# Exchanging two seats of an expert loop, and a last layer norm whose middle tiles are scaled by ScalarE and stored by an adding DMA

## Chip, cores and metric

One core of a Trainium2 chip. The metric is the device time in microseconds (us) of one execution, the median of several. Everything is float32.

## What is computed

A decoder block over 1024 tokens of width 1024: a first layer norm, one input projection that feeds three token mixers, their gated sum through an output projection, a norm, then a mixture of 64 experts (8 per token, capped routing with slots) plus a shared expert plus a gated per-token embedding, and a last norm. What the change touches are the end of the expert sum and this last norm:

```
ffn = routed + shared
ple = sigmoid(h @ ple_w_g + ple_b_g) * (p @ ple_w_e)
out = layer_norm(alpha * h + ffn + ple, ln2_g, ln2_b)
layer_norm(x, g, b) = (x - mean) * rsqrt(var + 1e-5) * g + b
```

## The kernel before

The tokens lie as 8 tiles of 128 rows on the partitions (NT = 8, P = 128, D = 1024, HALF = 512). Five queues run side by side: SyncE issues nearly all loads and stores, TensorE multiplies, ScalarE and VectorE evict and combine, GpSimd issues the indirect DMAs. Their order is written out by hand and tied by semaphores; each `wait_ge` holds back all that stands behind it on its engine.

**The expert loop.** The experts are ranked on the chip by their number of tokens. `place_order()` (L81) gives the order in which ranks are worked, a "seat" r for each; `rank_rows` gives the number of rows of a rank, 216 down to 128. A seat with over 128 rows has a second piece. 63 seats are worked in this loop (NS = 63), the last block (rank 63 and what spills) in a loop of its own. The end of the order is now, seat: rows, 57: 152, 58: 128, 59: 152, 60: 128, 61: 152, 62: 128.

For each seat GpSimd gathers the tokens' rows in four quarters and their gates (L3387: 5 DMAs, 7 with a second piece), VectorE turns them (L3208), TensorE forms gate and up (L2660 for seats with two pieces, L2705 with one piece), ScalarE and VectorE form the hidden rows, for a one-piece seat TensorE turns these (L2712) and ScalarE copies them (L2878), TensorE forms the down product (L2668 for the first piece, L2683 for a second one of up to 32 rows), ScalarE and VectorE evict each half, scaled by the gate (L2845, L2847, L3264, L3270), and GpSimd adds the rows into `acc_scratch` in DRAM (L3403, `add_place`). TensorE's order is: turn seat r if it has one piece, gate and up of seat r + 1, down of seat r. With r = 61 the first rows of the spill block are turned too (L2717), and the turning of seat 62 comes between the first and the second piece of seat 61's down product. An add waits until all adds of earlier seats have landed (`x_out`); the two pieces of one seat don't wait for each other. GpSimd's order is: gather r, add r - 3.

**The spill loop.** After the last add GpSimd waits for all adds (`x_out`, L3451), reads the number of spill blocks (1 here), copies two columns of indices (L3456, L3457), waits for the block's output (`s_y`, L3459) and adds it (L3461). After its landing it raises `n_go`.

**The end.** SyncE then loads the 8 tiles of `acc_scratch` (L2457). The second half of the embedding term of tiles 6 and 7 (LATE = 6) is computed late: TensorE L2783 and L2785, ScalarE's sigmoid `late_gate` (L2894), VectorE's `late_sum` (product L3343, sum L3347). Statistics: tiles 0 and 1 on VectorE (ON_DVE = 2, L275 and L276), tiles 2 to 7 on ScalarE, one pass for the mean (L2907) and one for the squares (L2909). GpSimd forms rstd for pairs of tiles (L3480 or L3483, and a power, L3485). VectorE then does two operations per tile, (x - mean) * g (L3359, L3362) and * rstd + b (L3363), and SyncE stores each tile (L2461).

Of the kernel before, what the change touches and what calls it, by code (L numbers as in the profile page):

```python
# [10 lines left out]
ALU = mybir.AluOpType  # L11
ACT = mybir.ActivationFunctionType
AX = mybir.AxisListType

P = 128
# [65 lines left out]
def place_order():  # L81

    double = [r for r in range(NE - 1) if rank_rows(r) > P]
    single = [r for r in range(NE - 1) if rank_rows(r) == P]
    double = [r for i in range(len(double) // 2) for r in (double[i], double[-1 - i])]
    at = {r: (i + 0.5) / len(double) for i, r in enumerate(double)}
    at.update({r: i / (len(single) - 1) for i, r in enumerate(single)})
    return sorted(range(NE - 1), key=lambda r: (at[r], r)) + [NE - 1]
# [82 lines left out]
def build(nc, a, out):  # L171

    ctx = ExitStack()
    with ctx:
# [1936 lines left out]
        with nc.Block() as block:  # L2111
# [176 lines left out]
            ON_DVE = 2  # L2288
            n_junk = [carve(D, hT_at + (2 + i) * D) for i in range(2)]
# [63 lines left out]
            def _(sp):  # L2353
# [14 lines left out]
                sp.dma_start(sh_dn, a["sh_w_down"].rearrange("(f p) n -> p f n", p=P)).then_inc(f_w, 16)  # L2368

# [88 lines left out]
                ov = out[0].rearrange("(t p) d -> t p d", p=P)  # L2458
                for t in range(NT):
                    sp.wait_ge(n_out, t + 1)  # L2460
                    sp.dma_start(ov[t], acc[:, t, :]).then_inc(n_st, 16)  # L2461
                sp.wait_ge(n_st, 16 * NT)
# [326 lines left out]
            def _(act):  # L2789
# [105 lines left out]

                late_gate(0)
                for t in range(ON_DVE, NT):
                    i = t - ON_DVE
                    if t == LATE - 2:
                        late_gate(1)  # L2900
                    if t < LATE:
                        act.wait_ge(n_in[t], 16)
                    else:
                        act.wait_ge(f_pr, 2 * PU + 2 * (t - LATE) + 2)
                    if i:
                        act.wait_ge(n_sq, i)
                    nc.scalar.activation(n_junk[0], acc[:, t, :], ACT.Copy, scale=-1.0 / D, accum_out=n_neg[:, t:t + 1]).then_inc(n_mean, 1)  # L2907
                    act.wait_ge(n_mean, i + 1)
                    nc.scalar.activation(n_junk[1], acc[:, t, :], ACT.Square, bias=n_neg[:, t:t + 1],  # L2909
                                         accum_out=n_sum[:, t:t + 1]).then_inc(n_sq, 1)  # L2910

            @block.vector
            def _(v):
# [426 lines left out]
                def late_sum(i):  # L3340
                    v.wait_ge(f_em, 2 * PU + i + 1)
                    v.wait_ge(f_sg, KEPT + i + 1)
                    nc.vector.tensor_tensor(t_y[i], t_y[i], PS[:, 4 + i, :], ALU.mult).then_inc(f_pr, 1)  # L3343
                    v.wait_ge(n_in[LATE + i], 16)
                    v.wait_ge(f_pr, 2 * PU + 2 * i + 1)
                    dst = acc[:, LATE + i, HALF:D]
                    nc.vector.tensor_tensor(dst, dst, t_y[i], ALU.add).then_inc(f_pr, 1)  # L3347

                for t in range(ON_DVE):
                    v.wait_ge(n_in[t], 16)  # L3350
                    ln_stats(v, link, acc, n_stats, n_mv, t).then_inc(n_stat, 1)
                v.wait_ge(n_par, 32)
                for t in range(NT):
                    v.wait_ge(n_rstd, t // 2 * 2 + 2)
                    if t == ON_DVE:
                        late_sum(0)
                        late_sum(1)
                    if t < ON_DVE:
# [7 lines left out]
            def _(pool):  # L3366
# [84 lines left out]
                pool.wait_ge(x_out, 16 * chunks(NS))  # L3451
                n = n_spills(pool)
                with pool.Fori(0, n) as j:
# [4 lines left out]
                    pool.wait_ge(s_idx, 2 * j + 2)  # L3458
                    pool.wait_ge(s_y, 2 * j + 4)  # L3459
# [16 lines left out]
                for t in range(0, NT, 2):  # L3476
# [8 lines left out]
                    nc.gpsimd.tensor_tensor(pair_rs, pair_rs, nhalf[:, 0:2], ALU.pow).then_inc(n_rstd, 1)  # L3485

# [53 lines left out]
```

## Time and profile before

| | us |
|---|---|
| timed runs | 2323.99, 2320.51, 2314.73 (median 2320.51) |
| profiled execution | 2312.25 |
| its span | 2310.4 |
| busy TensorE, VectorE, GpSimd, ScalarE | 2254.1, 1164.8, 759.8, 465.5 |

The span is the time from the first to the last event that the profiler saw in one execution. An engine is busy while it runs instructions; weight loads of TensorE run beside its matmuls. A row of the timeline gives start, duration, engine, line, operation, output and input with their shapes, and in brackets how long the engine had been idle and who released it. The chain of waits is followed back from the last instruction.

### The profile page before, as it was taken

How to read it: one execution, taken by the hardware profiler on the slowest of the kernel's cores; microseconds unless marked ns; L12 is line 12 of the kernel's file. 1: busy time of each engine (PE TensorE's matmuls, PEld its weight loads, DVE VectorE, ACT ScalarE, POOL GpSimd, SP SyncE). 2: the span in 40 equal slices, each digit the busy share in tenths (PEclk: the TensorE clock that was granted, in tenths of full speed). 3: DMA queues.
4: the chain of work that ended last, by engine and by line, in shares of the span. 5: the costliest groups of instructions: out<-in, count | busy, mean ns of one | idle time of the engine just before them, and what ended most of it. 6: DMA issues, size and time to landing. Idle time of an engine off the chain costs nothing.

```text
span 2310.4 us, 26761 instructions
## 1 busy us (share of the span) xinstructions
PE 2254.1 (98%) x9630; PEld 1322.1 (57%) x9630; DVE 1164.8 (50%) x2026; ACT 465.5 (20%) x779; POOL 759.8 (33%) x757
## 2 busy tenths in 40 slices
PE   8999999999999999999999999999999999999995
PEld 4784554445795444444445477566666665665653
DVE  6633887887747445465673756323222232232325
ACT  3001115655341111101011100111111111111113
POOL 1000110003521000000000256576677676777652
PEclk9999999999999999999999999999999999999998
DMA  7212011112002021010604122899999999999985
GB/s 289 85 37 73 1 37 60 55 62 85 3 29 91 28 91 52 30 55 28 228 19 182 68 56 67 319 354 357 351 345 351 308 353 309 341 346 359 339 260 181
DMA packets 142566, 386.12 MB, mean 167 GB/s; under 512 B 22685, under 2 KB 51601, under 8 KB 141411
## 3 DMA queue, kind: packets, MB, share of 16 engines
q1 hardware_dynamic: 110242, 307.49, 36.1%
q0 software_dynamic: 31152, 70.09, 12.0%
q10 hardware_dynamic: 1040, 6.83, 0.7%
q8 instruction: 78, 1.28, 0.2%
q14 instruction: 54, 0.43, 0.1%
HBM read 328.86 MB, written 66.58 MB: 171 GB/s over the span
## 4 chain that ended last, share of the span: by engine, by line
PE 91%; DVE 4%; issue 2%; DMA 1%; ACT 1%; POOL 0%; another core or an unknown queue 0%; SPq 0%; POOLq 0%; DVEq 0%; ACTq 0%
PE banks L2660 13%; PE banks L1898 12%; PE banks L2668 10%; PE banks L2705 9%; PE banks L450 6%; PE banks L1910 6%; PE banks L1122 5%; PE banks L2502 4%; PE banks L2608 4%; PE banks L497 3%; PE banks L339 2%; PE banks L2487 2%; PE banks L1134 2%; PE banks L2596 1%; PE banks L2683 1%
## 5 line engine op out<-in xcount | busy, mean ns | idle before, releaser
L3387 POOL DMA_INDIRECT arena<-hp_scratch,arena x300 | 305.4, 1018 | 103.6 <-issue 93.9
L2660 PE MATMUL banks<-arena 128*128 128x136 f32 (+8 forms) x2240 | 319.5, 302 | 11.2 <-issue 10.9
L2660 PEld LDWEIGHTS banks<-arena 128*128 128x128 f32 x2240 | 309.9, 194 | 20.4 <-issue 20.1
L1898 PE MATMUL banks<-arena 128*128 128x512 f32 x672 | 290.5, 592 | 0.0
L2668 PE MATMUL banks<-arena 128*128 128x512 f32 (+1 forms) x528 | 237.5, 592 | 0.4 <-ACT arena L2845 0.3
L1898 PEld LDWEIGHTS banks<-arena 128*128 128x128 f32 x672 | 127.2, 189 | 160.1 <-issue 160.1
L2705 PE MATMUL banks<-arena 128*128 128x512 f32 x464 | 207.9, 600 | 4.7 <-DVE arena L3208 4.7
L3403 POOL DMA_INDIRECT acc_scratch<-arena x97 | 150.7, 1553 | 133.1 <-DVE arena L3281 46.7
L285 POOL TENSOR_SCALAR arena<-arena 128x1 f32<-128x1 f32 x16 | 4.9, 308 | 565.5 <-DVE arena L276 565.5
L3208 DVE STREAM_TRANSPOSE arena<-arena 128x1024 f32<-128x1024 f32 (+3 forms) x97 | 96.4, 1000 | 155.5 <-DMA arena<-gt_scratch,arena 145.9
L2668 PEld LDWEIGHTS banks<-arena 128*128 128x128 f32 (+1 forms) x528 | 97.1, 188 | 111.4 <-issue 110.0
L2705 PEld LDWEIGHTS banks<-arena 128*128 128x128 f32 x464 | 88.3, 191 | 120.7 <-issue 120.7
L1122 PE MATMUL banks<-arena 128*128 128x512 f32 x336 | 147.9, 594 | 0.3 <-DVE arena L1499 0.3
L1910 PE MATMUL banks<-arena 128*128 128x512 f32 x336 | 146.3, 592 | 0.0
L450 PE MATMUL banks<-arena 128*128 128x256 f32 (+1 forms) x560 | 145.1, 421 | 0.0
L3270 DVE TENSOR_SCALAR arena<-banks,arena 128x512 f32<-128x512 f32 (+4 forms) x75 | 56.3, 751 | 173.4 <-PE banks L2668 80.3
L2043 DVE TENSOR_TENSOR arena<-arena,banks 128x512 f32<-128x512 f32 x84 | 56.5, 687 | 162.6 <-PE banks L1898 162.6
L2845 ACT ACTIVATE arena<-banks,arena 128x512 f32<-128x512 f32 (+7 forms) x97 | 66.5, 685 | 352.4 <-DMA acc_scratch<-arena 158.2
L450 PEld LDWEIGHTS banks<-arena 128*128 128x128 f32 x560 | 105.9, 189 | 39.1 <-issue 26.8
L1122 PEld LDWEIGHTS banks<-arena 128*128 128x128 f32 x336 | 62.6, 189 | 83.6 <-issue 82.2
L1910 PEld LDWEIGHTS banks<-arena 128*128 128x128 f32 x336 | 63.5, 189 | 80.8 <-issue 80.8
L3387 POOL DMA_INDIRECT arena<-gt_scratch,arena x99 | 97.0, 980 | 30.2 <-issue 29.6
(478 smaller groups left out, 2986.6 us busy)
## 6 DMA issues: line engine op xcount, KB each, us to landing
arena<-in_exp_w_gu SPq DMA_DIRECT2D x64, 2048.0 KB, 11.6
arena<-in_exp_w_down SPq DMA_DIRECT2D x64, 1024.0 KB, 13.5
arena<-in_w_in SPq DMA_DIRECT2D x20, 1024.0 KB, 5.4
arena<-in_w_in SPq DMA_DIRECT2D x6, 2048.0 KB, 8.5
arena<-in_w_branch SPq DMA_DIRECT2D x12, 512.0 KB, 6.6
arena<-in_ple_w_g SPq DMA_DIRECT2D x3, 2048.0 KB
hp_scratch<-arena SPq DMA_DIRECT2D x10, 512.0 KB, 3.3
acc_scratch<-arena SPq DMA_DIRECT2D x10, 512.0 KB, 3.6
```

The costliest lines, as they stand in the source:

```text
L450: last = nc.tensor.matmul(PS[:, 4 + n % 4, 0:width], lhs(k), rhs(k), start=(k == 0), stop=(k == 3))
L1122: last = nc.tensor.matmul(PS[:, q_bank(n), :], w[:, k, :], tok[:, k, :], start=(k == 0), stop=(k == 3))
L1898: last = nc.tensor.matmul(PS[:, g % 4, :], lhs[:, k, :], rhs[:, k, :], start=(k == 0), stop=(k == 3))
L1910: last = nc.tensor.matmul(PS[:, 4 + g % 4, :], lhs[:, k, :], rhs[:, k, :], start=(k == 0), stop=(k == 1))
L2502: last = nc.tensor.matmul(PS[:, 4 + n % 4, :], x[:, k, :], w[:, k, :], start=(k == 0), stop=(k == 3))
L2608: last = nc.tensor.matmul(PS[:, (2, 3, 6, 7)[n % 4], 0:CQ], x[:, k, :], w[:, k, :], start=(k == 0), stop=(k == 3))
L2660: last = nc.tensor.matmul(PS[:, bank + part, f * n:(f + 1) * n], weights[:, k, part * FF + f * P:part * FF + (f + 1) * P], x[:, k, 0:n], s ...
L2668: last = nc.tensor.matmul(PS[0:n, bank + j, :], hid[:, f, lo:lo + n], weights[:, f, j * HALF:(j + 1) * HALF], start=(f == 0), stop=(f == 1))
L2705: last = nc.tensor.matmul(PS[:, pair(r), :], x[:, k, :], gu[r % RING][:, k, :], start=(k == 0), stop=(k == KD - 1))
L3208: nc.vector.transpose(x, src).then_inc(x_xt, 1)
L3387: nc.gpsimd.indirect_dma_start(out=rows[0:n, :], out_offset=None, in_=table, in_offset=bass.IndirectOffsetOnAxis(ap=at, axis=0), bounds_ch ...
L3403: nc.gpsimd.indirect_dma_start(out=acc_d, out_offset=bass.IndirectOffsetOnAxis(ap=slot_i[0:n, block:block + 1], axis=0), in_=rows[0:n, :], ...
```

## The change

1. The last two entries of the order before rank 62 are exchanged: seat 60 now has two pieces (152 rows) and seat 61 one (128).
2. The wait for all adds, `x_out`, moves from ahead of the spill loop into it, between the wait for the copied indices and the wait for the block's output.
3. Tiles 2, 3 and 4 (`SCALED`) of the last norm: SyncE writes the bias row ln2_b into their part of the output early on, behind the shared expert's weights. VectorE does only (x - mean) * g, no longer behind rstd; ScalarE multiplies by rstd (tile 2 between its tiles 6 and 7, tiles 3 and 4 behind tile 7); GpSimd stores them by a DMA that adds to the output, behind the last rstd. The other five tiles stay as they were.
4. VectorE's late products are split from the late sums: the first product goes ahead of the statistics of tile 0, the second between the two sums, and the wait for tile 2's rstd no longer stands ahead of them.

```diff
@@ place_order
-    return sorted(range(NE - 1), key=lambda r: (at[r], r)) + [NE - 1]
+    order = sorted(range(NE - 1), key=lambda r: (at[r], r))
+    order[-3], order[-2] = order[-2], order[-3]
+    return order + [NE - 1]
@@ names
+            SCALED = (2, 3, 4)
+            n_cen, n_scl, n_add = sem("n_centred"), sem("n_scaled"), sem("n_added")
+            N_PARAMS = 16 * (2 + len(SCALED))
@@ SyncE, behind the load of sh_w_down
+                ov = out[0].rearrange("(t p) d -> t p d", p=P)
+                for t in SCALED:
+                    sp.dma_start(ov[t], row("ln2_b", 0, D)).then_inc(n_par, 16)
@@ SyncE, the end
-                for t in range(NT):
-                    sp.wait_ge(n_out, t + 1)
+                for i, t in enumerate(t for t in range(NT) if t not in SCALED):
+                    sp.wait_ge(n_out, i + 1)
                     sp.dma_start(ov[t], acc[:, t, :]).then_inc(n_st, 16)
-                sp.wait_ge(n_st, 16 * NT)
+                sp.wait_ge(n_st, 16 * (NT - len(SCALED)))
+                sp.wait_ge(n_add, 16 * len(SCALED))
@@ ScalarE
+                def scaled(t):
+                    act.wait_ge(n_cen, SCALED.index(t) + 1)
+                    act.wait_ge(n_rstd, t // 2 * 2 + 2)
+                    nc.scalar.activation(acc[:, t, :], acc[:, t, :], ACT.Copy, scale=n_rs[:, t:t + 1]).then_inc(n_scl, 1)
@@ ScalarE, behind the squares of tile t
+                    if t == NT - 2:
+                        scaled(SCALED[0])
+                for t in SCALED[1:]:
+                    scaled(t)
@@ VectorE
-                def late_sum(i):
+                def late_product(i):
                     v.wait_ge(f_em, 2 * PU + i + 1)
                     v.wait_ge(f_sg, KEPT + i + 1)
                     nc.vector.tensor_tensor(t_y[i], t_y[i], PS[:, 4 + i, :], ALU.mult).then_inc(f_pr, 1)
+
+                def late_sum(i):
                     v.wait_ge(n_in[LATE + i], 16)
...
+                late_product(0)
                 for t in range(ON_DVE):
...
-                v.wait_ge(n_par, 32)
+                v.wait_ge(n_par, N_PARAMS)
                 for t in range(NT):
-                    v.wait_ge(n_rstd, t // 2 * 2 + 2)
                     if t == ON_DVE:
                         late_sum(0)
+                        late_product(1)
                         late_sum(1)
+                    if t in SCALED:
+                        v.wait_ge(n_sq, t - ON_DVE + 1)
+                        nc.vector.scalar_tensor_tensor(acc[:, t, :], acc[:, t, :], n_neg[:, t:t + 1], n_g, ALU.add, ALU.mult).then_inc(n_cen, 1)
+                        continue
+                    v.wait_ge(n_rstd, t // 2 * 2 + 2)
@@ GpSimd
-                pool.wait_ge(x_out, 16 * chunks(NS))
                 n = n_spills(pool)
                 with pool.Fori(0, n) as j:
...
                     pool.wait_ge(s_idx, 2 * j + 2)
+                    pool.wait_ge(x_out, 16 * chunks(NS))
                     pool.wait_ge(s_y, 2 * j + 4)
@@ GpSimd, behind the last rstd
+                pool.wait_ge(n_par, N_PARAMS)
+                ov = out[0].rearrange("(t p) d -> t p d", p=P)
+                for i, t in enumerate(SCALED):
+                    pool.wait_ge(n_scl, i + 1)
+                    nc.gpsimd.dma_start(ov[t], acc[:, t, :], accum_op=ALU.add).then_inc(n_add, 16)
```

## Rows read from the trace of the kernel before

**Rows 1.** The page, parts 1 and 4: totals, and the chain by engine.

```profile
PE 2254.1 (98%) x9630; PEld 1322.1 (57%) x9630; DVE 1164.8 (50%) x2026; ACT 465.5 (20%) x779; POOL 759.8 (33%) x757
...
PE 91%; DVE 4%; issue 2%; DMA 1%; ACT 1%; POOL 0%; another core or an unknown queue 0%; SPq 0%; POOLq 0%; DVEq 0%; ACTq 0%
```

**Rows 2.** Chain of waits, 2230 to 2311: start, us, what.

```profile
2255.22 3.86 DMA acc_scratch<-arena
...
2259.85 6.39 DMA acc_scratch<-arena
...
2268.60 6.12 DMA acc_scratch<-arena
...
2306.07 1.28 DVE arena L3363
```

**Rows 3.** Timeline around seat 62's down product and the spill output.

```profile
2249.76 0.38 PE L2712 MATMUL banks<-arena 128*128 128x128 f32 x2
...
2250.08 1.06 PE L2683 MATMUL banks<-arena 128*24 128x512 f32 x8
...
2250.46 1.50 ACT L2845 ACTIVATE arena<-banks,arena 128x512 f32<-128x512 f32 x2
...
2251.40 3.67 PE L2668 MATMUL banks<-arena 128*128 128x512 f32 x8 [0.27 <-ACT arena L2845]
...
2266.96 0.75 DVE L3332 TENSOR_SCALAR arena<-banks,arena 128x512 f32<-128x512 f32 x1 [3.06 <-PE banks L2668]
```

**Rows 4.** Timeline of GpSimd: seat 61's first add and the spill add.

```profile
2251.99 1.61 POOL L3403 DMA_INDIRECT acc_scratch<-arena  x1 [1.83 <-ACT arena L2845]
...
2268.60 1.58 POOL L3461 DMA_INDIRECT acc_scratch<-arena  x1 [0.86 <-POOL arena L3457]
```

**Rows 5.** The page's gathers, and the timeline of seat 60.

```profile
L3387 POOL DMA_INDIRECT arena<-hp_scratch,arena x300 | 305.4, 1018 | 103.6 <-issue 93.9
...
2208.45 1.25 DVE L3208 STREAM_TRANSPOSE arena<-arena 128x1024 f32<-128x1024 f32 x1 [1.59 <-DMA arena<-gt_scratch,arena]
...
2215.13 7.04 PE L2705 MATMUL banks<-arena 128*128 128x512 f32 x16
```

**Rows 6.** Timeline of SyncE's queue, 1140 to 1190.

```profile
1143.32 2.85 SPq L2368 DMA_DIRECT2D arena<-in_sh_w_down  x1
...
1186.03 2.47 SPq L2372 DMA_DIRECT2D hp_scratch<-arena  x2
```

**Rows 7.** Timeline of VectorE in the last norm.

```profile
2279.21 1.42 DVE L275 BATCH_NORM_STATS2 arena<-arena 128x6 f32<-128x512 f32 x2 [11.04 <-DMA arena<-acc_scratch]
...
2283.66 1.29 DVE L3359 SCALAR_TENSOR_TENSOR arena<-arena 128x1024 f32<-128x1024 f32 x1 [1.25 <-POOL arena L3485]
...
2287.50 1.28 DVE L3363 SCALAR_TENSOR_TENSOR arena<-arena 128x1024 f32<-128x1024 f32 x1
...
2289.37 0.69 DVE L3343 TENSOR_TENSOR arena<-arena,banks 128x512 f32<-128x512 f32 x1 [0.59 <-POOL arena L3485]
...
2292.17 1.28 DVE L3362 SCALAR_TENSOR_TENSOR arena<-arena 128x1024 f32<-128x1024 f32 x1
...
2294.69 1.28 DVE L3362 SCALAR_TENSOR_TENSOR arena<-arena 128x1024 f32<-128x1024 f32 x1
```

**Rows 8.** Timeline of ScalarE at the end.

```profile
2276.73 0.60 ACT L2894 ACTIVATE arena<-banks 128x512 f32<-128x512 f32 x1 [7.79 <-PE banks L2785]
...
2294.64 1.06 ACT L2907 ACTIVATE arena<-arena 128x1024 f32<-128x1024 f32 x1
...
2296.87 0.19 ACT L2909 ACTIVATION_READ_ACCUMULATOR arena<-arena 128x1 f32 x1
```

**Rows 9.** Timeline of GpSimd: the first and the last power.

```profile
2282.82 0.74 POOL L3485 TENSOR_TENSOR arena<-arena 128x2 f32<-128x2 f32 x1
...
2297.42 1.61 POOL L3485 TENSOR_TENSOR arena<-arena 128x2 f32<-128x2 f32 x1
```

**Rows 10.** Stores of the output, line L2461, all eight.

```profile
DMA to landing us min/median/max: 2.6/2.6/3.1
```

More of the change, by code:

```diff
@@ L2457, in _ @@
                     sp.dma_start(acc[:, t, :], av[:, t, :]).then_inc(n_in[t], 16)
-                ov = out[0].rearrange("(t p) d -> t p d", p=P)
-                for t in range(NT):
-                    sp.wait_ge(n_out, t + 1)
+                for i, t in enumerate(t for t in range(NT) if t not in SCALED):
+                    sp.wait_ge(n_out, i + 1)
                     sp.dma_start(ov[t], acc[:, t, :]).then_inc(n_st, 16)
-                sp.wait_ge(n_st, 16 * NT)
+                sp.wait_ge(n_st, 16 * (NT - len(SCALED)))
+                sp.wait_ge(n_add, 16 * len(SCALED))
             @block.tensor
```

## The prediction

> **What bounds the kernel now.** I read the page's totals and its chain first: TensorE is busy 98% of the span and carries 91% of the chain [rows 1]. Nothing that the change touches before its last 60 us adds or removes a matmul, so only two kinds of effect are open: a gap opened or closed in TensorE's queue, and the end, where TensorE has finished. The chain of waits over the last 60 us shows that end [rows 2]: the adds into acc_scratch follow one another (seat 61's second piece starts at 2255.22, seat 62 at 2259.85, the spill block at 2268.60 and lands at 2274.72), then the eight tiles are loaded, then the last norm runs on VectorE until 2307.35, and 3.05 us later the span ends at 2310.4. From 2287.5 on VectorE never rests except 0.59 us before the late sums [rows 7].
>
> The profiled execution took 2312.25 us, 1.85 more than its span. The three timed runs lie above it, with a median of 2320.51. All sums below are differences to the profiled execution.
>
> **Seats 60 and 61 exchanged.** Today seat 61 is the last with two pieces, and its small second piece (24 rows) is what makes the add of seat 62 late: 2255.22 + 3.86, then 0.8 to the issue. Afterwards seat 61 has one piece, seat 60 two. TensorE's work is the same, but its order isn't. Now, between the two transposes for seat 62 (2249.76) and the down product of seat 62 (2251.40), TensorE has the 1.06 us of seat 61's second down product to do; only 0.27 us are idle, for ScalarE, which copies the turned hidden rows and then evicts seat 61's first half, in 2250.46 to about 2251.2 [rows 3]. In the new order that second product has been done a seat earlier (with seat 60, after its own down product), and ScalarE still needs the same time after seat 61's down product. So the gap grows from 0.27 to about 1.3 us and TensorE is later by 1.03 from there. The spill block's two products and everything behind move with it: VectorE's last half of the spill output, ready now at 2266.96 + 0.75 = 2267.71, will be ready at about 2268.75.
>
> **The wait on x_out moved into the loop.** Today GpSimd first waits for seat 62's add (landed 2259.85 + 6.39 = 2266.24), then loads the count and copies two indices; it starts the add 2.36 us after the landing. Then it only needs about 0.75 after it, as between the landing 2259.1 and the issue 2259.85 [rows 2]. But it also needs the spill output, 2267.71, and from there to the start at 2268.60 lie 0.89 us [rows 3, 4]. Both chains are nearly level now, so shortening one gives nothing alone. In the new order: seat 61's add starts 1.03 us later than 2251.99 [rows 4], at 2253.0; at 6.1 to 6.4 us it lands at 2259.3; seat 62 starts at 2260.0 and lands at 2266.4; that would let the spill add start at 2267.2. The output lets it start at 2268.75 + 0.89 = 2269.6. The later decides: **+1.0 us**. Bounds: minus 0.1 if the gap in TensorE does not open, +1.3 if all of ScalarE's time shows.
>
> Gathers: seat 60 now needs 7 instead of 5, two more at 1.02 + 0.3 us each, 2.6 in all. Its rows were turned by 2208.45 + 1.25 = 2209.7 and TensorE took them at 2215.13, which leaves 5.4 us [rows 5]. Nothing. If it weren't covered, it would cost what exceeds 5.4.
>
> **Bias into the output.** Three more DMAs of 512 KB behind the shared weights on SyncE. The last issue there takes 2.85 us from 1143.32, and SyncE's next starts at 1186.03, since it waits for the first permuted tile [rows 6]. At the pace of that dear issue the three take 9 us of some 40 that are free. Nothing; without that room up to 9 us of SyncE's queue ahead of the permuted stores. The wait on n_par for 80 instead of 32 comes some 1100 us later.
>
> **VectorE's end.** All times here are in the old frame; the +1.0 is added at the end. The first late product needs the first late gate (2276.73 + 0.60 [rows 8]) and goes where VectorE stands for 11.04 us until tile 0 lands at 2279.2 [rows 7]; uncovered it would cost 0.69. Tiles 0 and 1 end as before; the last of their four operations starts at 2287.50. The wait for tile 2's rstd no longer stands ahead of the late sums, so the first late sum starts at 2288.71 instead of 2290.16, the second product at 2289.3, the second sum at 2290.1, tile 2 at 2290.7 instead of 2292.17. Tiles 2, 3, 4 lose their second operation: from tile 2 to tile 3 VectorE takes 2.52 us for two operations [rows 7], so 1.26 for one. Tile 5 starts at 2294.5 and is done by 2297.0.
>
> Then VectorE meets a new wait. Tile 6 needs the rstd of 6 and 7, which GpSimd takes from ScalarE's last square. ScalarE now scales tile 2 between tiles 6 and 7: one operation like the 1.06 us one of [rows 8] (2294.64), so its last read ends at 2297.06 + 1.1 = 2298.15. GpSimd starts the power today 0.36 us after it, at 2297.42, and it takes 1.61; the first one took 0.74, and ran in the 1.25 us in which VectorE stood until 2283.66 [rows 7, 9]. As VectorE will be standing and waiting for exactly this one, I take 0.74: rstd at 2299.25. VectorE stands about 2.3 us, then does tiles 6 and 7 in 5.1 and ends at 2304.45 instead of 2307.35: 2.9 us earlier, end by that path 2307.5 (the same 3.05 behind it).
>
> What the rows show of the power (0.74 beside a resting VectorE, 1.61 beside one that runs operations with two SBUF inputs) is what the Trainium skill states in "SBUF — State Buffer", section Who interferes with whom: such a VectorE operation keeps out a GpSimd instruction that reads SBUF. By it the price is the shorter one; by the longer one GpSimd's stores and the end come 0.9 later.
>
> **Stores by adding.** ScalarE's scaling of 3 and 4 ends at 2300.5, under GpSimd's own queue: GpSimd's three DMAs stand behind the rstd of 6 and 7. The first starts 0.75 behind 2299.25, at 2300.0. No direct DMA of GpSimd stands in the trace. Nearest is the add of 128 rows of 4 KB: 1.58 on GpSimd, 6.12 from start to landing [rows 2, 4]. With 0.3 between them they start at 2300.0, 2301.9, 2303.8; the last lands at 2309.95, and the span ends about 0.4 behind a landing (the 3.05 after VectorE's last operation, less the 2.6 that a store of SyncE takes [rows 10]). End 2310.35: the tail gains **nothing** (2310.4 before). Bounds from below: issues as cheap as a gather's (1.02 + 0.3), landing as fast as the small add (3.86): 2306.5 + 0.4, under VectorE's own path, so 2307.5, minus 2.9. From above: no overlap among the three, each 4.54 behind the other (6.12 less 1.58): 2306.1, 2310.7, 2315.2, end 2315.6, +5.2. I take the like row, with overlap, since seat 61's second add, issued 3.2 us behind the first, landed 3.86 after its own start and only 1.0 after the first can have landed (2251.99 + 6.12 = 2258.1) [rows 2, 4].
>
> Sum: +1.0 before the loads, 0 behind them: **+1.0 us**, 2313.3 on the profiled scale. The mean of the four executions known is 2317.9; with +1.0 that is **2319**.
>
> **Rivals.** (a) The direct DMA is cheaper than the indirect one, since no index is read: then the stores hide under VectorE's path, tail minus 2.9, in all -1.9, 2316. For it: gathers' 1.02. Against it: their rows are shorter. (b) The other side: the three accumulating transfers queue one behind another; tail +5.2, in all +6.2, 2324. It decides from the point where each takes over 1.9 us of its own before the next can move. For it: no two full adds ever overlap in this trace. (c) GpSimd can't issue while VectorE works: the stores start only after 2304.45, the last at 2308.3, landing at 2314.4 and ending at 2314.8, in all +5.4, 2323. The adds of the trace show no such hold, but VectorE mostly rested beside them. (d) The gap in TensorE does not open and the tail goes as forecast: 0, 2318.
>
> On (c) the same page of the Trainium skill warns, under "SBUF: two separate sides", that VectorE operations in a two-port mode starve GpSimd's descriptor writing, and infers that a two-input one doesn't; no run here shows either. By its inference (c) is off.
>
> **How the numbers follow.** Forecast 0.5, (a) 0.25, (b) 0.13, (c) 0.05, (d) 0.07. None reaches 0.5% (11.6 us), which is about what a measurement of this kernel can tell from no change; the three runs alone spread by 9.3. Only scatter can carry it there: faster 0.04, slower 0.05, same 0.91. The range takes the cases from -1.9 to +6.2 with the spread of the runs on both sides: 2311 to 2327. The forecast's own range is -1 to +3 us on either scale.
>
> **What would show it.** TensorE: an idle time of 1.3 us ahead of seat 62's down product, released by ScalarE's eviction. GpSimd: the spill add's start at about 2269.6, released by the spill output and not by seat 62's add. VectorE: standing 2.3 us ahead of tile 6, for GpSimd; ScalarE's scaling of tile 2 ahead of tile 7. The chain's end: GpSimd's last store, not SyncE's. It is wrong if the spill add starts before 2268.6, if the last landing is a SyncE store by a clear margin, or if the span changes by over 5 us.

## The result and the profile after

The changed kernel takes 2329.26 us (median of 17 runs, 2322.67 to 2333.29), the kernel before on the same chips 2321.07 (17 runs, 2314.73 to 2325.20): ratio 1.0031, 95% interval 1.0021 to 1.0041, so 4.9 to 9.5 us slower, by 7.2 in the middle. The profiled execution took 2326.72 us with a span of 2324.9. It was forecast at 2319 within 2311 to 2327, at +1.0 us, so it lies outside the range.

Totals and the chain of the page after, against [rows 1]:

```profile
PE 2258.2 (97%) x9630; PEld 1325.7 (57%) x9630; DVE 1161.7 (50%) x2023; ACT 468.1 (20%) x782; POOL 762.7 (33%) x760
...
PE 91%; DVE 3%; issue 2%; ACT 1%; DMA 1%; POOL 0%; another core or an unknown queue 0%; SPq 0%; ACTq 0%; DVEq 0%; POOLq 0%
```

TensorE is busy 4.1 us longer with the same 9630 matmuls. Part of the reason is the granted clock: from seat 2 of the expert loop on it stood at 0.5 of full speed (1.2 GHz instead of 2.4) for 27 us in all, before for 17, and a matmul at half clock counts as busy for longer (more on this below). The chain of waits after (start, us, what), against [rows 2]:

```profile
2259.80 0.69 ACT arena L2853
2260.50 0.25 issue
2260.74 3.67 PE banks L2676 x8
...
2276.30 0.76 DVE arena L3349
...
2278.14 6.33 DMA acc_scratch<-arena
...
2285.59 6.96 DMA arena<-acc_scratch
...
2313.60 1.28 DVE arena L3388
```

The spill add starts at 2278.14 instead of 2268.60, 9.5 us later where 1.0 was forecast. The last VectorE operation ends at 2314.88, and the span only 10.0 us behind it (before: 3.05). Timeline of TensorE around seat 62's down product, against [rows 3]:

```profile
2259.11 0.38 PE L2720 MATMUL banks<-arena 128*128 128x128 f32 x2
2260.74 3.67 PE L2676 MATMUL banks<-arena 128*128 128x512 f32 x8 [1.26 <-ACT arena L2853]
```

The gap is there as forecast, 1.26 us. The end on ScalarE, VectorE and GpSimd, against [rows 7 to 9]:

```profile
2305.23 1.13 ACT L2907 ACTIVATE arena<-arena 128x1024 f32<-128x1024 f32 x1
...
2301.51 3.67 DVE L3380 SCALAR_TENSOR_TENSOR arena<-arena 128x1024 f32<-128x1024 f32 x3
...
2309.76 1.29 DVE L3387 SCALAR_TENSOR_TENSOR arena<-arena 128x1024 f32<-128x1024 f32 x1 [1.40 <-POOL arena L3510]
...
2309.04 0.69 POOL L3510 TENSOR_TENSOR arena<-arena 128x2 f32<-128x2 f32 x1
2309.68 2.82 POOL L3515 DMA_DIRECT2D out<-arena  x3
```

VectorE's part, the inserted scaling and the short power (0.69) came as forecast. The stores didn't. For GpSimd's store line L3515 and SyncE's last waits the trace says:

```profile
L3515 POOL DMA_DIRECT2D out<-arena x3: 1000/1244/1447, 2309.7 to 2311.1; - x3
...
DMA to landing us min/median/max: 5.6/8.9/12.0
```

```profile
SPq L2470 <- DMA out<-arena: 7.8, 1, 7.8
SPq L2113 <- PEq L2113: 1.4, 1, 1.4
```

The second line gives the time from a store's own issue to its landing. They are issued 0.7 us apart, at 2309.68, 2310.36 and 2311.05, and land at 2315.29, 2319.28 and 2323.07: 4.0 and 3.8 us behind one another. SyncE's last two stores, which are plain, share the DMA engines with them: issued at 2312.40 and 2314.91, they land at 2320.97 and 2323.24, over 8 us after their issue, where such a store took 2.6 before:

```profile
L2468 SPq DMA_DIRECT2D out<-arena x5: 332/332/338, 2297.1 to 2314.9; - x5
...
DMA to landing us min/median/max: 2.6/3.1/8.6
```

So both paths end together, and the last landing is SyncE's by 0.17 us, no clear margin. From GpSimd's last landing 1.8 us pass to the end of the span (0.4 from the last landing before). The trace's records show what fills them: GpSimd's closing instruction, a DRAIN at L2113, ends at 2324.68, 1.6 us behind GpSimd's last landing, and the span 0.2 us later.

For what follows two lengths are used: the **tail**, from the issue of the eight tile loads (first SyncE row with arena<-acc_scratch) to the end of the span, and the **head**, all before it. Before: head 2274.98, tail 35.42. After: head 2284.73, tail 40.17. So the tail lost 4.75 us and the head, in these two executions, 9.75.

### The profile page after: what moved, and what is told of

It is laid out like the page before. It is cut to its first block, busy times and chain, and to the rows that moved or that the text cites. A ratio compares the mean times of both kernels' runs of the same rounds, so it can differ in the third digit from the quotient of the medians.

```text
span 2324.9 us, 26768 instructions
## 1 busy us (share of the span) xinstructions
PE 2258.2 (97%) x9630; PEld 1325.7 (57%) x9630; DVE 1161.7 (50%) x2023; ACT 468.1 (20%) x782; POOL 762.7 (33%) x760
## 4 chain that ended last, share of the span: by engine, by line
PE 91%; DVE 3%; issue 2%; ACT 1%; DMA 1%; POOL 0%; another core or an unknown queue 0%; SPq 0%; ACTq 0%; DVEq 0%; POOLq 0%
PE banks L2668 14%; PE banks L1900 12%; PE banks L2676 10%; PE banks L2713 9%; PE banks L452 6%; PE banks L1912 6%; PE banks L1124 5%; PE banks L2510 4%; PE banks L2616 4%; PE banks L499 3%; PE banks L341 2%; PE banks L2495 2%; PE banks L1136 2%; PE banks L2604 1%; PE banks L2691 1%
## 5 line engine op out<-in xcount | busy, mean ns | idle before, releaser
L2668 PE MATMUL banks<-arena 128*128 128x136 f32 (+8 forms) x2240 | 325.1, 304 | 15.9 <-issue 15.8
```

The source lines that it names most:

```text
L2668: last = nc.tensor.matmul(PS[:, bank + part, f * n:(f + 1) * n], weights[:, k, part * FF + f * P:part * FF + (f + 1) * P], x[:, k, 0:n], s ...
```

## Experiments

My theory after the result: the tail loses by the adding stores queueing (rival (b)); the head's 9.75 holds the gap's 1.2, and the rest is either chance or a second price of the exchange.

**Parts alone and parts undone.** Four kernels on one chip, before 2326.48 us (35 runs).

order_only:

```diff
 # kernel before
+    order[-3], order[-2] = order[-2], order[-3]
```

> Only the exchange of seats 60 and 61, all else as before. Theory A (the exchange costs one gap in TensorE and nothing more): idle of about 1.26 us ahead of seat 62's down product instead of 0.27, and +1.0 us against the kernel before. Rival B (two neighbouring two-piece seats also bring stalls in TensorE's instruction supply or in the gathers): +3 us or more, with longer idle rows in the gate and up products of seats 60 and 61. The spill add is not faster in either, since GpSimd's chain and the spill output were level.

norm_only:

```diff
 # changed kernel
-    order[-3], order[-2] = order[-2], order[-3]
 # wait on x_out back ahead of the spill loop
```

> Only the last norm's part of the change (bias in the output, ScalarE scales, three adding stores, late products split), seats and x_out wait as before. Theory A (the three adding stores follow one another in the DMA engines at 3.3 us each): from the issue of the tile loads to the span's end 40 us instead of 35.4, landings of the three stores at 5.6, 8.9 and 12.0 us after their issue, and +5 us in time. Rival B (the tail's loss belongs to the seat exchange or to chance): tail within 1 us of 35.4.

no_scaled:

```diff
 # changed kernel
-            SCALED = (2, 3, 4)
+            SCALED = ()
```

> The whole change without scaled tiles: seats exchanged, x_out wait moved, late products split, but all eight tiles stored by SyncE as before and no bias written early. Theory A: tail about 34 us, 1.4 shorter than before since the late sums no longer wait for tile 2's rstd; with the gap's +1.0 the time is within 1 us of before. Rival B (the change loses in the seats or by its code): still +4 us or more.

plain_store:

```diff
 # changed kernel
-                    nc.gpsimd.dma_start(ov[t], acc[:, t, :], accum_op=ALU.add).then_inc(n_add, 16)
+                    nc.gpsimd.dma_start(ov[t], acc[:, t, :]).then_inc(n_add, 16)
```

> The changed kernel, but GpSimd's three stores of tiles 2, 3 and 4 are plain and don't add (so the bias is left out of them). Theory A (adding is what makes the transfer dear): landings about 3 to 5 us after issue, GpSimd's path under VectorE's, the tail ends about 3 us behind VectorE's last operation, some 33 us after the loads' issue, 6 to 7 us less than the changed kernel. Rival B (three GpSimd DMAs of 512 KB beside SyncE's stores are slow whether they add or not): tail stays at 38 to 40 us.

Measured:

| kernel | us | ratio, 95% interval | tail |
|---|---|---|---|
| order_only | 2330.38 | 1.0011, 0.9994 to 1.0028 | 35.41 |
| norm_only | 2332.50 | 1.0024, 1.0004 to 1.0044 | 40.26 |
| no_scaled | 2331.55 | 1.0018, 1.0000 to 1.0037 | 34.71 |
| plain_store | 2327.85 | 0.9998, 0.9979 to 1.0016 | 32.79 |

The tail's loss is the norm's part alone: 40.26 without the exchange (the three stores land 5.5, 8.9 and 12.1 us after their own issues), and it is the adding. With plain stores it is 32.79, 7.4 us less than in the changed kernel. Each tail is one execution, and tile 0 lands anywhere from 3.7 to 5.6 us after the loads' issue; norm_only (3.75) and plain_store (3.66) agree in this, and lie 7.5 apart. The landings of GpSimd's three stores in plain_store, and the DMA engines' work while the stores run, first in plain_store and then in the changed kernel (columns: stretch, length, busy engines, clock, DMA share, GB/s):

```profile
DMA to landing us min/median/max: 3.1/3.8/4.4
```

```profile
2318.00:2322.00 4.00, 0.00 (x0) 0.00 (x0) 3.23 (x3) 0.00 (x0) 0.00 (x0) 0.50 0.99 389
```

```profile
2316.00:2322.00 6.00, 0.00 (x0) 0.00 (x0) 0.00 (x0) 0.00 (x0) 0.00 (x0) 0.50 1.04 276
```

Both keep the engines full; but at the end of the changed kernel they move 276 GB/s with that and not 389, though plain stores of SyncE are mixed in. By the DMA records a packet of 4 KB of GpSimd's stores occupies an engine for 327 ns (median) when it adds, 162 when it doesn't. The trace before held this price already: the packets of the spill add and of seat 62's add have a median of 328 ns. A store of 128 rows has 8 such packets for each of the 16 engines, by which I estimate 2.6 us of every engine for each store (8 x 0.328), without the plain ones between.

order_only has its tail unchanged (35.41) and the gap in TensorE. Its 1.0011 would be +2.6 us, between A and B; the traces decide it, below. no_scaled was expected within 1 us of before and came 4.2 slower, with an interval that begins at 0: a miss that the head explains only in part.

**Where the head differs.** The start times of all 9630 matmuls can be laid over one another, kernel by kernel. The kernel before, the changed one and the four above agree within 0.9 us at the loop's first matmul (1457.6 to 1458.4); the four of the next series start the loop at 1460.7 to 1465.5, so not all scatter lies in the loop. From there they part in steps, and nearly all of these lie within the gate and up products of six seats (seats 0 and 1 hold up to 3.8 us). For each seat this is the time from the first to the last matmul of that product, less the shortest seen for its number of rows (us; worked out from the trace; 0.0 stands for less than 0.12):

```
seat             5     14     25     36     45     56     59   20 to 60, others
rows           216    136    136    144    160    160    152
before         1.4    6.4    6.7    6.8    1.1    2.3    0.0   0.0
norm_only      1.3   10.3    9.1    8.8    0.8    5.3    0.0   0.0
xout_only      1.5    8.0    9.9    8.4    9.9    5.2    0.0   0.0
one_scaled     1.2    8.3    8.6    8.8    2.4    6.4    0.0   0.0
two_scaled     1.3    9.3    8.9    8.4    5.1    7.5    0.0   0.0
after          6.4    2.1    7.2    6.9    5.1    5.7    0.1   0.0
order_only     4.0    9.8   10.3   10.5    0.6    7.9    1.3   up to 0.3
no_scaled      1.1   10.0    9.7    8.2    4.6    7.7    1.4   up to 0.1
plain_store    1.3   10.3    8.4    8.5    1.0    7.3    2.3   0.0
swap_filled    4.4   10.9   10.1    9.4    0.7    7.4    1.4   up to 0.3
```

Each of the six is the first of two neighbouring seats with two pieces. The exchange makes a seventh such pair, 59 and 60, and seat 59 stalls in all five kernels with the exchange (0.1 to 2.3, mean 1.3) and in none of the five without it. The rows show no releaser of these pauses, only "issue": TensorE waited for nothing that the profile shows. The texts on record here read this as TensorE being starved of instructions; that is a reading, and the section on it below comes back to it. Seat 59 in norm_only, then in order_only:

```profile
2213.64 8.43 PE L2667 MATMUL banks<-arena 128*128 128x152 f32 x64
```

```profile
2222.01 5.82 PE L2662 MATMUL banks<-arena 128*128 128x152 f32 x41
2228.02 3.69 PE L2662 MATMUL banks<-arena 128*128 128x152 f32 x23 [0.19 <-issue]
```

9.7 us instead of 8.4 for the same 64 matmuls. Two things follow. The exchange costs 1.3 on top of the gap in the mean (0.1 in the changed kernel's own profile). And the profiled execution of before, on which all sums rested, was an exceptionally light one: its stalls sum to 28.6 us (seats 0 and 1 included), those of the other four kernels with the old order to 39 to 44. In the changed kernel it is 37.5, so of the head's 9.75 us 8.9 are stalls, nearly all of them in seats that the exchange doesn't touch, and 1.2 lie behind seat 59 (below).

Not all of a stall is a pause. In 45 of these 70 products the granted clock fell from 1.0 to 0.5 after the first pauses, and rose again some microseconds later. In norm_only's seat 14 (10.3 us) the pauses begin after the 30th matmul; 2.9 us of them had passed when the clock fell, and nearly all that was left of the product ran at 0.5 (columns as above, TensorE first):

```profile
1637.70:1644.80 7.10, 4.22 (x34) 3.95 (x33) 2.44 (x5) 1.07 (x2) 5.62 (x5) 1.00 1.02 381
1644.80:1655.00 10.20, 8.08 (x29) 6.88 (x29) 0.55 (x1) 0.40 (x1) 4.03 (x4) 0.50 1.02 333
```

At half clock a matmul takes twice as long from start to start (of 168 columns, in more_gathers's seat 30 below, 0.28 us instead of 0.14). Counting one more full-clock step for each matmul begun at half clock, I estimate that 7 us (before) to 13 us (order_only, xout_only) of an execution's stalls are half clock, 12 in the changed kernel, and the rest pauses. Seat 59's stalls are pauses alone.

From the end of seat 59's product to seat 62's down product the exchanged kernels lose another 1.2 us against before (the changed kernel 1.19, order_only 1.19, no_scaled 1.30; plain_store 1.75, 0.56 of it a last pause in seat 59's down product; norm_only 0.00): the gap, 0.99 wider, and 0.2 beside it.

**Doses of the adding store, and the two chains.** Before here 2331.36 us (35 runs).

xout_only:

```diff
 # kernel before
-                pool.wait_ge(x_out, 16 * chunks(NS))
...
                     pool.wait_ge(s_idx, 2 * j + 2)
+                    pool.wait_ge(x_out, 16 * chunks(NS))
```

> Only the wait on x_out moved behind the copied indices, all else as before. Theory A (GpSimd's chain and the spill output were level): the spill add still starts about 0.9 us behind VectorE's last half of the spill output, time within 0.3 us of before. Rival B (the 2.36 us between landing and issue were on the path): 1.6 us less. It is also a second profile with the old order of seats: A expects TensorE's times between the gate and up products of seat 59 and seat 62's down product to agree with the kernel before within 0.1 us, and to differ earlier by stalls of its instruction supply.

one_scaled (two_scaled: `SCALED = (2, 3)`):

```diff
 # changed kernel, old order of seats
-            SCALED = (2, 3, 4)
+            SCALED = (2,)
-                    if t == NT - 2:
-                        scaled(SCALED[0])
-                for t in SCALED[1:]:
+                for t in SCALED:
                     scaled(t)
```

> Old order of seats, x_out wait moved, late products split, and only tile 2 scaled by ScalarE (behind its last square) and stored by adding. Theory A (one adding store of 512 KB takes 5.6 us from issue to landing, each further one 3.3 more): its store lands at 5.5, under VectorE's path; tail 32.6 us, 2.8 less than before, time about -3 us. Rival B (an adding store of GpSimd is slow by itself, at 9 to 12 us): tail 35 or more.

> As the kernel with one scaled tile, but tiles 2 and 3. Theory A: the two stores are issued 1 us apart and land 5.6 and 8.9 us after their issue, so the tail ends with the second of them at about 33.9, between the kernel with one and the one with three. Rival B (the price is not one of the number of adding stores in line): the tail is that of one scaled tile or of three.

swap_filled:

```diff
 # order_only, x_out wait moved; TensorE
-                    if r + 2 == NS:
-                        ...
-                        spill_turned()
...
                     if r + 2 == NS:
                         hidden_columns(NS - 1)
+                        ...
+                        spill_turned()
 # ScalarE and VectorE
-                        spill_rows()     # ahead of seat 61's outputs
+                        spill_rows()     # behind them
```

> Seats 60 and 61 exchanged, x_out wait moved, last norm as before; in addition the turning of the first spill rows (0.94 us of TensorE) goes behind the turning of seat 62's hidden rows, and ScalarE and VectorE evict it behind seat 61's outputs. Theory A (the exchange costs TensorE its cover for ScalarE): idle ahead of seat 62's down product falls from 1.26 to about 0.3 us, TensorE is 0.2 us later than before from there instead of 1.2; but GpSimd then issues the spill gathers ahead of seat 61's add, and the chain of adds is later, so the time is +0.5 us or more. Rival B (the gap has another cause, as a late hidden column): the idle time stays over 1 us.

| kernel | us | ratio, 95% interval | tail | landings of the adding stores |
|---|---|---|---|---|
| xout_only | 2334.39 | 1.0011, 0.9997 to 1.0024 | 35.19 | |
| one_scaled | 2331.20 | 0.9995, 0.9984 to 1.0006 | 34.72 | 6.3 |
| two_scaled | 2331.95 | 1.0000, 0.9986 to 1.0015 | 37.19 | 6.2, 9.2 |
| swap_filled | 2334.32 | 1.0006, 0.9991 to 1.0020 | 36.73 | |

The last of one, two, three adding stores lands 6.3, 9.2, 12.0 us after its own issue: 3 us more for each further one, as theory A has it. From landing to landing it is 3.7 us with two (2326.95 and 2330.61) and 4.0 and 3.8 with three. The tails are longer than theory A said (32.6 and 33.9), and one_scaled, expected at about -3 us, measured -1.2 (-3.7 to 1.4). In one_scaled the lone store landed 2.8 us ahead of SyncE's last and isn't the bound. There VectorE's last store comes out at 3.7 behind its operation instead of 3.05, 0.8 is a tile 0 that landed later (5.00 us after the issue, before 4.23), and VectorE stood 0.58 us ahead of tile 4 for an rstd whose power took 1.74 beside its own operations. In two_scaled the second adding store landed at 34.5 us of the tail, SyncE's last store behind it at 36.0, and GpSimd's DRAIN ended at 37.0. In swap_filled and xout_only the late product wasn't split, and both tails are those of before up to the landing of tile 0 (5.51 and 4.02).

xout_only's spill add starts 1.09 us behind VectorE's last half of the spill output. Its last three rows of GpSimd and VectorE:

```profile
2281.31 1.58 POOL L3403 DMA_INDIRECT acc_scratch<-arena  x1 [3.37 <-DMA acc_scratch<-arena]
...
2290.11 1.58 POOL L3461 DMA_INDIRECT acc_scratch<-arena  x1 [6.91 <-DVE arena L3290]
...
2288.27 0.75 DVE L3332 TENSOR_SCALAR arena<-banks,arena 128x512 f32<-128x512 f32 x1 [3.06 <-PE banks L2668]
```

So the moved wait brought nothing, as forecast; its time of 1.0011 would be +2.6 us, where theory A allowed 0.3, with an interval (-0.7 to 5.6) that holds both. From the end of seat 59's gate and up product to seat 62's down product it agrees with the kernel before to 0.01 us, as theory A had it. One thing was overlooked: the moved wait costs a little. In the seven kernels with it whose spill add is bound by the output, that add starts 1.08 to 1.09 us behind the output, in the six with the wait ahead of the loop (of all fourteen profiled here) 0.75 to 0.91, and 0.89 in the profile of before: 0.2 us. Why wasn't looked for. swap_filled's gap is closed, and the add then waits for the chain of adds instead (seat 62's add from 2289.17, the spill add 1.36 us behind the output):

```profile
2277.53 1.12 PE L2719 MATMUL banks<-arena 128*128 128x128 f32 x8
2278.94 3.67 PE L2670 MATMUL banks<-arena 128*128 128x512 f32 x8 [0.30 <-ACT arena L2846]
```

The gap was cover taken away from ScalarE, and covering it anew only shifts the bound to the adds. swap_filled's measured +1.4 us (-2.1 to 4.7) can't tell this from no change; the rows do.

**What makes TensorE pause.** Before here 2322.19 us (17 runs).

big_first:

```diff
 # kernel before
+    for i in (14, 25, 36):
+        order[i], order[i + 1] = order[i + 1], order[i]
```

> The kernel before, with the two seats of three neighbouring two-piece pairs exchanged (14 and 15, 25 and 26, 36 and 37), so that the one with more rows (176, 176, 168) comes first and the smaller (136, 136, 144) second. In the profiles so far TensorE is starved of instructions only in the gate and up product of the first of two neighbouring two-piece seats: 7 to 10 us each in seats 14, 25 and 36 (136, 136, 144 rows), 1 to 6 in seats 5, 45, 56 (216, 160, 160 rows), about 1.3 in seat 59 of the exchanged order, and nothing elsewhere. Theory A (a block of weight loads and matmuls of fewer columns uses its instructions up faster than they arrive): stalls of 2 to 5 us each in place of 7 to 10, and 8 to 18 us less in all (ratio 0.992 to 0.997). Rival B (the neighbourhood alone makes the stall, whatever the rows): the stalls stay at 7 to 10 us, ratio 1.000.

dense_singles:

```diff
 # kernel before, TensorE, r in (20, 31, 42)
-                    for k in range(KD): ... PS[:, pair(r), :] ... gu[r % RING][:, k, :]
+                    for c in range(4):
+                        for k in range(KD): ... PS[:, pair(r), c * P:(c + 1) * P] ... gu[r % RING][:, k, c * P:(c + 1) * P]
```

> The kernel before, but in seats 20, 31 and 42 (128 rows, each behind a two-piece seat) the 16 gate and up matmuls of 512 columns are cut into 64 of 128 columns, with as many weight loads; the transfers are the same. Theory A (the stall comes of the density of TensorE's own instructions in two neighbouring blocks): new stalls of over 1 us in the gate and up products of seats 19, 30 and 41, where all profiles so far show 0.0. Rival B (it comes of the additional gathers of a second two-piece seat, which share the DMA engines with the instruction fetches): no new stalls in 19, 30, 41.

more_gathers:

```diff
 # kernel before, GpSimd, gather_place(r) for r in (20, 31, 42)
+                        for g in range(2):
+                            gather(xgB[i][:, g * QD:(g + 1) * QD], hq_d, quad_i[...], P, x_more, 4 * SEQ - 1)
```

> The kernel before, but for seats 20, 31 and 42 (128 rows, each behind a two-piece seat) GpSimd gathers two more quarters into the unused second-piece buffer, as many DMAs as for a two-piece seat; TensorE's program is the same. Theory A (density of TensorE's instructions): no stalls in seats 19, 30, 41. Rival B (the gathers): new stalls of over 1 us there.

Of dense_singles and more_gathers there is one execution each, 2324.59 and 2340.76 us, against 2322.19 (2314.53 to 2327.80) before; more_gathers lies above all 17 of before. It stalls in seats 19, 30 and 41: 2.6, 6.2 and 8.5 us, together 17, where all ten profiles above have 0.0. Seat 30 there, and in the kernel before:

```profile
1854.82 3.01 PE L2661 MATMUL banks<-arena 128*128 128x168 f32 x20
1858.15 0.30 PE L2661 MATMUL banks<-arena 128*128 128x168 f32 x1 [0.32 <-issue]
1858.88 0.40 PE L2661 MATMUL banks<-arena 128*128 128x168 f32 x1 [0.42 <-issue]
1860.27 0.73 PE L2661 MATMUL banks<-arena 128*128 128x168 f32 x4 [1.00 <-issue]
1861.70 4.14 PE L2661 MATMUL banks<-arena 128*128 128x168 f32 x16 [0.70 <-issue]
```

```profile
1849.70 4.72 PE L2660 MATMUL banks<-arena 128*128 128x168 f32 x32
1854.26 3.60 PE L2668 MATMUL banks<-arena 128*128 128x512 f32 x8
```

The clock is part of this stall too: it stood at 0.5 from 1861.5 to 1864.9. Two more gathers of GpSimd, with TensorE's program unchanged, make the stall: rival B. dense_singles has none in 19, 30 and 41, as B says, but it has them in the cut seats themselves, which neither theory had named. Seat 42:

```profile
2003.69 6.78 PE L2707 MATMUL banks<-arena 128*128 128x128 f32 x54
2011.17 0.73 PE L2707 MATMUL banks<-arena 128*128 128x128 f32 x5 [0.70 <-issue]
2012.60 0.61 PE L2707 MATMUL banks<-arena 128*128 128x128 f32 x4 [0.70 <-issue]
2014.02 0.27 PE L2707 MATMUL banks<-arena 128*128 128x128 f32 x1 [0.81 <-issue]
```

The next seat (43, 144 rows) has seven gathers. So it takes both: a block of 64 matmuls with 64 weight loads on TensorE, and seven gathers in a row on GpSimd for the seat behind it. A two-piece seat ahead of a one-piece seat has the first, a one-piece seat ahead of a two-piece seat the second, and neither stalls. How the gathers hold up TensorE no run here shows, but the traces speak against one reading of it, that its instructions come late. They come by DMA, on a queue of their own:

```profile
q8 instruction: 78, 1.28, 0.2%
```

These are the 78 packets of 16 KB in the execution of before; TensorE runs about 250 instructions from one to the next, so I take them for TensorE's, and each takes about 1 us. While seat 30 stalls in more_gathers (1857 to 1868) there is none among the queues, though the engines are full:

```profile
## 3 DMA queue, kind: packets, MB, share of 16 engines
q1 hardware_dynamic: 659, 2.60, 60.7%
q0 software_dynamic: 456, 1.24, 42.0%
```

The one before it had landed at 1839.4, the next started at 1871.6, and TensorE had run on before that. Over all fourteen profiles 90 products stall by over 1 us, and in 88 no packet of q8 is under way from the first pause to the end (the two others are seats 36 and 42 of dense_singles). The pauses begin after the 29th to 39th of the 64 matmuls (45th to 48th in the cut seats), whether these have 136 columns or 216. So "starved of instructions" isn't shown. What else it is stays open, also whether the recording of the profile has a part in it, since every execution here was recorded.

big_first measured 2316.66 us, ratio 0.9982 (0.9969 to 0.9996): 4 us faster, less than theory A's 8 to 18. Its stalls in seats 14, 25 and 36 are 4.8, 5.4 and 5.9, between theory A's 2 to 5 and rival B's 7 to 10, together 16.0, where the ten kernels above have 16 to 31 (mean 25.9); seat 45 had 7.1. Part of that is the clock, which neither theory had named: it fell in one of the three products, where it falls in two or three of them in each of the ten. Counted as above, half clock accounts for 1.6 of the 16.0, and in the ten for 8.1 of the 25.9, so of the 9.9 us less 6.5 are clock and 3.4 pauses.

combined, big_first with one_scaled:

> What the runs so far speak for, in one kernel: the three neighbouring pairs with the larger seat first, seats 60 and 61 in the old order, late products split, x_out wait moved, and one tile only (2) scaled by ScalarE and stored by adding. If the two gains add up (0.9982 for the pairs, 0.9995 for the end, each with its own uncertainty of about 0.0012): ratio 0.9977, some 5 us less than the kernel before; tail 34 to 34.7 us; stalls of seats 14, 25 and 36 at 5 to 6 us each. If the pairs' gain was chance, the ratio is that of the end alone, 0.9995, with stalls of 7 to 10.

2324.47 us against 2328.92, ratio 0.9978 (0.9959 to 0.9998), tail 33.71, stalls of 6.0, 7.1 and 2.9 in the three seats (said: 34 to 34.7, and 5 to 6 each). By its interval it is 0.5 to 9.5 us faster than the kernel before; the changed kernel wasn't run beside it.

## Why the prediction was wrong, step by step

- **The adding stores, the step that failed.** The prediction took the three stores "with overlap" (6.12 us from start to landing each, 1.9 apart), and so put the tail's change at 0. Its ground was the landing of seat 61's second add, but that piece has 24 rows and was no evidence for full ones: a packet that adds occupies an engine twice as long as a plain one, so three full stores queue and land 4.0 and 3.8 us behind one another, with SyncE's plain stores between them. Measured: +4.75 us in the tail (norm_only +4.84), of it 3.4 in the landing (38.3 after the loads' issue, forecast 35.0) and 1.4 between GpSimd's last landing and the end.
- **The end behind the last landing.** 0.4 us was right for a store of SyncE. For GpSimd's own it is the DRAIN that bounds: it ends 1.6 to 2.6 us behind GpSimd's last landing in the five kernels with adding stores, and 1.6 in plain_store too, where SyncE's last landing covers it. So it is no price of the adding.
- **Rival (b)** had this mechanism, with 0.13 and a tail of +5.2. That its number comes so near is partly luck: it has the last landing at 40.2 us after the loads' issue, measured 38.3, and knows nothing of the DRAIN, and the two misses cancel for the most part. It named 1.9 us of a store's own as the point from which it decides; the packets in the trace before give 2.6.
- **The issues' price** was 0.7 us from start to start, cheaper than the 1.9 taken; that was rival (a)'s ground, and it gained nothing, because the queue behind was the bound.
- **The gap in TensorE**: right, 1.26 for 1.3. Its cost from there is 1.2 (+1.0 forecast).
- **The exchange beyond the gap**: missing. "Gathers: nothing" was reckoned by when the rows are needed, and that held; what wasn't asked is who else suffers while seven gathers are issued. Seat 59 stalls, 1.3 in the mean of five kernels.
- **The x_out wait and the two level chains**: right (xout_only, swap_filled), but for the 0.2 us that the moved wait costs.
- **VectorE's end**: right but for its length of rest, 1.40 us ahead of tile 6 instead of 2.3, and with it an end at 30.15 after the loads' issue. Forecast was 29.5 (2304.45 less 2274.98); tile 0 came 1.07 later than before, which accounts for more than the difference. The late products saved what was said: no_scaled's tail is 0.7 shorter, although its tile 0 landed 0.8 later.
- **The power** took 0.69 beside a resting VectorE, 1.61 and 1.74 beside a busy one. The Trainium skill ("SBUF — State Buffer", Who interferes with whom) has it that a VectorE instruction with two SBUF inputs contends with a GpSimd instruction that reads SBUF; these rows agree. Rival (c) is out: the three issues ran 2309.68 to 2312.50 while VectorE did two-input operations from 2309.76 on, as the inference that the prediction cites there has it.
- **The scale.** "The mean of the four executions" leaned on a profiled execution with stalls 10 to 15 us shorter than in the other four profiles of the old order; with 2321.07 as the base the forecast would have been 2322, still 7 us below the measured time.
- **Its own signs of being wrong.** The span changed by 14.5 us, over the 5 that it named. The last landing was SyncE's, but only by 0.17 us.

The sum of what was found: 4.75 + 1.2 + 1.3 + 0.2 = 7.5 us, measured 7.2 (4.9 to 9.5). The terms come from single profiles, so an agreement as close as this is partly luck. For the parts: norm_only 4.8 (measured 5.6), order_only 2.5 (2.6), plain_store 0.1 (-0.5), two_scaled 2.0 (0.0, -3.3 to 3.5). no_scaled, 2.0, has 4.2 measured (0 to 8.6), and xout_only, 0.0, has 2.6 (-0.7 to 5.6); what lies beyond the sum in these stays open within their intervals.

## To carry to other kernels

A DMA that adds must be priced by the DMA engines' time and not by its issue: ask how many full-sized ones will be in the queue at once, and have them land under other work or keep them few. When an order of work is changed, look at which dense engine programs and which bursts of gathers come to lie side by side, and read the rows that wait on "issue", and the granted clock beside them, before a name is given to the loss. And before resting a sum on one profiled execution, look at how it lies to the timed ones: here it was below all of them.

## What the hardware showed

- Adding stores of 512 KB to DRAM: a lone one landed 6.3 us after its issue, the first of three 5.6, and each further one 3.7 to 4.1 us behind the one ahead when issued 0.7 us apart; 327 ns a packet of 4 KB against 162 plain, and 276 GB/s with plain stores mixed in where plain ones reach 389.
- GpSimd's closing DRAIN ended 1.6 to 2.6 us behind the landing of its own last store, adding or plain; where that came last, the span ended 1.8 us (changed kernel) or 2.8 us (norm_only) behind the landing, against 0.4 behind a store of SyncE.
- TensorE lost up to 10.9 us within one block of 64 float32 matmuls. From seat 2 on, stalls of over 1 us came only where seven gathers are issued for the seat behind. All stalls of the ten kernels sum to 29 to 49 us of an execution, and they are the larger part of the scatter among these profiled executions. 7 to 13 us of them is a granted clock of 0.5 that follows the pauses; the pauses themselves have no releaser in the profile, and in 88 of 90 stalls over 1 us no packet of TensorE's instruction queue is under way.
